# Grouped-query attention: row maxima of the later heads moved among the key-major products, probability sums split over two engines, and results written one step later in two other stages

## The diff under test

In grouped-query attention the query-major part keeps heads 0 and 1; the scores of the other heads are made in pieces of up to 512 keys, in a ring of two banks (6 and 7), among the key-major work of pairs 0 and 1. The output sums use banks 4 and 5 for every pair, and ScalarE copies them to SBUF. One half of the additions of probabilities goes to GpSimd. The reciprocal is cut in four. In neighbourhood attention the result of tile n-1 is written after the maximum of tile n+2. In the HGRN stage `out(lvl - 1)` moves from the end of a level to its middle.

```diff
@@ -1504,7 +1504,9 @@
                     inverse(n)
                     if n + 2 < N:
                         negmax(n + 2)
-                    result(n)
+                    if n:
+                        result(n - 1)
+                result(N - 1)
                 for b in (0, 2):
                     dve.wait_ge(s_yt.h, s_yt.at(b + 1))
                     nc.vector.tensor_copy(yb[:, b], y_banks(b)).then_inc(s_yd.h, 1)
...
@@ -1555,6 +1558,31 @@
             slot_of[("ctx_out", b)] = len(slot_of)
     slot_of[("total", PAIRS - 1)] = len(slot_of)
     n_slots = len(slot_of)
+
+    def pieces(h):
+        return [("piece", h, t, i) for t in range(n_t) for i in range(3 if t < SEQ // P else 1)]
+
+    def rows(h):
+        return [("row", h, i, 0) for i in range(n_b)]
+    second = pieces(1)
+    prologue = pieces(0) + second[:12] + rows(0) + second[12:] + rows(1)
+    ring, beside = list(prologue), {}
+    for b in range(PAIRS - 1):
+        heads = 2 * b + 2, 2 * b + 3
+        for kt in range(TT):
+            todo = {5: rows(heads[0]), 9: rows(heads[1])}.get(kt, [])
+            if kt < 8:
+                ps, part = pieces(heads[kt // 4]), kt % 4
+                todo = todo + ps[len(ps) * part // 4:len(ps) * (part + 1) // 4]
+            beside[b, kt] = list(range(len(ring), len(ring) + len(todo)))
+            ring += todo
+    piece_no, row_no = {}, {}
+    for e, entry in enumerate(ring):
+        (piece_no if entry[0] == "piece" else row_no)[e] = len(piece_no if entry[0] == "piece" else row_no)
+    last_piece = {h: max(e for e, x in enumerate(ring) if x[:2] == ("piece", h)) for h in range(HEADS)}
+
+    def ring_bank(e):
+        return 6 + e % 2
...
         def adds(g):
-
             return g // TT * (TT - 1) + max(g % TT, 1)
+
+        def add(e, op, done, b, kt, half):
+            g = b * TT + kt
+            e.wait_ge(s_p.h, s_p.at(slot_of[("score", b, kt, half)] + 1))
+            n = b * (TT - 1) + kt - 1
+            if kt > 1:
+                e.wait_ge(done.h, done.at(n))
+            elif b:
+                e.wait_ge(s_u.h, s_u.at(slot_of[("total", b - 1)] + 1))
+            first = pt[:, (g - 1) % 3, half] if kt == 1 else acc[:, half]
+            op.tensor_tensor(acc[:, half], first, pt[:, g % 3, half], ALU.add).then_inc(done.h, 1)
 
         with nc.Block() as block:
             @block.sync
...
@@ -1643,6 +1676,10 @@
                     if h == 1:
                         pool.wait_ge(s_qlo.h, s_qlo.at(1))
                     nc.gpsimd.tensor_tensor(qs[low, h], qraw[low, h % 3, 0:tokens], qs[low, h].bitcast(F32), ALU.subtract).then_inc(s_qlo.h, 1)
+                pool.wait_ge(s_qlo.h, s_qlo.at(HEADS))
+                for b in range(PAIRS):
+                    for kt in range(1, TT):
+                        add(pool, nc.gpsimd, s_addp, b, kt, 1)
 
...
@@ -1656,20 +1693,32 @@
                     act.wait_ge(s_qhi.h, s_qhi.at(h + 1))
                     nc.scalar.copy(qm[0:HD, h], qs[0:HD, h].bitcast(F32)).then_inc(s_qm.h, 1)
 
-                def rows(h):
-                    for i, (t0, t1) in enumerate(batches):
-                        n = h * n_b + i
-                        act.wait_ge(s_mr.h, s_mr.at(n + 1))
-                        nc.scalar.copy(qm[HD:HD + 2, h, t0 * P:t1 * P], k.psum[HD:HD + 2, 6 + n % 2, 0:(t1 - t0) * P]).then_inc(s_row.h, 1)
+                def row(e):
+                    _, h, i, _ = ring[e]
+                    t0, t1 = batches[i]
+                    act.wait_ge(s_ring.h, s_ring.at(e + 1))
+                    nc.scalar.copy(qm[HD:HD + 2, h, t0 * P:t1 * P], k.psum[HD:HD + 2, ring_bank(e), 0:(t1 - t0) * P]).then_inc(s_row.h, 1)
+
+                def rows_among(es):
+                    for e in es:
+                        if ring[e][0] == "row":
+                            row(e)
+
+                def out_copy(b):
+                    act.wait_ge(s_pv.h, s_pv.at((b + 1) * TT))
+                    if b:
+                        act.wait_ge(s_o.h, s_o.at(b))
+                    nc.scalar.copy(ob[:], out_ps).then_inc(s_oc.h, 1)
                 keys(0)
                 queries(0)
                 keys(1)
                 queries(1)
                 queries(2)
-                for h in range(HEADS):
-                    rows(h)
-                    if h + 3 < HEADS:
-                        queries(h + 3)
+                queries(3)
+                rows_among(range(len(prologue) - n_b))
+                queries(4)
+                rows_among(range(len(prologue) - n_b, len(prologue)))
+                queries(5)
...
                     u = slot_of[("total", b)]
                     if b:
-                        act.wait_ge(s_inv.h, s_inv.at(b))
+                        act.wait_ge(s_inv.h, s_inv.at(4 * b))
                     take(u, tot[:], slot(u).rearrange("p a t -> p (a t)"), ACT.Copy)
                 for b in range(PAIRS):
                     for kt in range(TT):
                         g = b * TT + kt
+                        rows_among(beside.get((b, kt), []))
                         if g >= 3:
                             act.wait_ge(s_pv.h, s_pv.at(g - 2))
-                            act.wait_ge(s_add.h, s_add.at(2 * adds(g - 3)))
+                            act.wait_ge(s_add.h, s_add.at(adds(g - 3)))
+                            act.wait_ge(s_addp.h, s_addp.at(adds(g - 3)))
+                        if kt == 0 and b:
+                            out_copy(b - 1)
                         for half in range(2):
                             u = slot_of[("score", b, kt, half)]
                             take(u, pt[:, g % 3, half], slot(u).rearrange("p a t -> p (a t)"))
@@ -1698,43 +1751,39 @@
                         if b:
                             act.wait_ge(s_co.h, s_co.at(b))
                         take(u, oc[:], slot(u)[:, :, 0:CTX], ACT.Copy)
+                out_copy(PAIRS - 1)
                 total(PAIRS - 1)
 
...
-                def scores(w):
-                    h, t = divmod(w, n_t)
-                    if t == 0:
+                def entry(e):
+                    kind, h, t, i = ring[e]
+                    if e >= 2 and e - 2 in piece_no:
+                        pe.wait_ge(s_pc.h, s_pc.at(piece_no[e - 2] + 1))
+                    elif e >= 2:
+                        pe.wait_ge(s_row.h, s_row.at(row_no[e - 2] + 1))
+                    if kind == "row":
+                        pe.wait_ge(s_lo2.h, s_lo2.at(h + 1))
+                        t0, t1 = batches[t]
+                        for q in range(t0, t1):
+                            ins = nc.tensor.matmul(k.psum[HD:HD + 2, ring_bank(e), (q - t0) * P:(q - t0 + 1) * P], nb2[:, h, q], k.ident[:], start=True, stop=True)
+                        ins.then_inc(s_ring.h, 1)
+                        return
+                    if t == 0 and i == 0:
                         pe.wait_ge(s_qlo.h, s_qlo.at(h + 1))
                         pe.wait_ge(s_qz.h, s_qz.at(h + 1))
                         if h == 0:
                             pe.wait_ge(s_one.h, s_one.at(2))
                         pe.wait_ge(s_qm.h, s_qm.at(h + 1))
                         pe.wait_ge(s_klo.h, s_klo.at(kv(h) + 1))
-                    if w >= 2:
-                        pe.wait_ge(s_nb.h, s_nb.at(w - 1))
                     toks = slice(t * P, (t + 1) * P)
...
-                    at = keys_of(t)[0][0]
-                    for t0, tn in keys_of(t):
-                        nc.tensor.matmul(score_set(w)[:, t0 - at:t0 - at + tn], qs[:, h, toks], khi[:, kv(h), t0:t0 + tn], start=True, stop=False)
-                        ins = nc.tensor.matmul(score_set(w)[:, t0 - at:t0 - at + tn], qm[:, h, toks], kx[:, kv(h), t0:t0 + tn], start=False, stop=True)
-                    ins.then_inc(s_s.h, 1)
-
-                def turn_max(h):
-                    pe.wait_ge(s_lo2.h, s_lo2.at(h + 1))
-                    for i, (t0, t1) in enumerate(batches):
-                        n = h * n_b + i
-                        if n >= 2:
-                            pe.wait_ge(s_row.h, s_row.at(n - 1))
-                        for t in range(t0, t1):
-                            ins = nc.tensor.matmul(k.psum[HD:HD + 2, 6 + n % 2, (t - t0) * P:(t - t0 + 1) * P], nb2[:, h, t], k.ident[:], start=True, stop=True)
-                        ins.then_inc(s_mr.h, 1)
-                for w in range(HEADS * n_t):
-                    scores(w)
-                    if w % n_t == 3 and w >= n_t:
-                        turn_max(w // n_t - 1)
-                turn_max(HEADS - 1)
-                pe.wait_ge(s_nb.h, s_nb.at(HEADS * n_t))
+                    t0, tn = keys_of(t)[i]
+                    out = k.psum[:, ring_bank(e), 0:tn]
+                    nc.tensor.matmul(out, qs[:, h, toks], khi[:, kv(h), t0:t0 + tn], start=True, stop=False)
+                    nc.tensor.matmul(out, qm[:, h, toks], kx[:, kv(h), t0:t0 + tn], start=False, stop=True).then_inc(s_ring.h, 1)
+                for e in range(len(prologue)):
```

(134 more changed lines are left out.)

## The computation

```python
HEAD_DIM, GQA_HEADS, GQA_KV_HEADS, NA_HEADS, HG_HEADS = 64, 6, 2, 6, 4
HG_CHUNK = 64; SEQ, CTX_LEN, DEPTH = 1024, 256, 2

def attend(q, k, v):        # grouped-query attention
    s = jnp.einsum('bqkgd,bskd->bkgqs', q, k) * (q.shape[-1] ** -0.5)
    p = jax.nn.softmax(s.astype(jnp.float32), axis=-1)
    return jnp.einsum('bkgqs,bskd->bqkgd', p, v)

# neighbourhood attention: a query row of the grid reads an 8 x 16 window with a bias, and all context keys
s_loc = jnp.einsum('bchd,bcijhd->bhcij', qr, kg) + bias
s_ctx = jnp.einsum('bchd,blhd->bhcl', qr, k_c)
p = jax.nn.softmax(jnp.concatenate([s_loc.reshape(...), s_ctx], -1), axis=-1)

# HGRN2, per chunk of 64 tokens
pair = jnp.where(incl, jnp.exp(jnp.minimum(diff, 0.0)), 0.0)
att = jnp.einsum('bhtk,bhsk,bhtsk->bhts', qc, kc, pair)
o = jnp.einsum('bhts,bhsv->bhtv', att, vc) + jnp.einsum('bhtk,bhkv->bhtv', qc * jnp.exp(cum), s)
```

## Where the time went without the edit

| | us |
|---|---|
| measured, median of 3 (lowest to highest) | 4240.18 (4238.06 to 4243.66) |
| profiled execution: its time / its span | 4241.93 / 4240.5 |
| PE / DVE / ACT / POOL busy in the span | 3715.3 / 1757.7 / 1067.3 / 208.5 |
| first query-major score (L1719), layer 0 | at 651.7 |
| first key-major score (L1750), layer 0 | at 750.3 |
| L1827, layer 1 (window 2870 to 2964), 48 wide maxima: busy / idle before | 69.4 / 13.0 |
| reciprocal of the totals, 128x1024 (L1838), each | 6.55 |
| VectorE addition of probabilities, 128x1024 (L1863), each | 1.22 |

### One profiled run, no edit

How to read it: one execution, slowest core, us unless ns; L and a number is a source line. 1 busy time by engine, 2 the same in 40 slices (tenths; PEclk the granted TensorE clock), 3 DMA queues, 4 the chain that set the end, 5 groups by cost and what they waited for, 6 DMA issues and landing times. The chain is left out here.

```text
span 4240.5 us, 52173 instructions
## 1 busy us (share of the span) xinstructions
PE 3715.3 (88%) x22306; PEld 3001.3 (71%) x22306; DVE 1757.7 (41%) x1933; ACT 1067.3 (25%) x1473; POOL 208.5 (5%) x118
## 2 busy tenths in 40 slices
PE   5999467979897999999997799567978969999997
PEld 3888345458775888888886688445468758888886
DVE  3112667555424232323225212667655343333334
ACT  2000332446314111111113200322556141111113
POOL 0000003003000000000000000003012000000000
PEclk7999779989898999999998899779989989999998
DMA  7433532031422111111113522431041311211111
GB/s 237 97 86 102 200 110 59 7 102 47 148 64 66 43 32 30 45 45 30 30 35 99 142 88 83 166 113 46 11 115 56 106 40 45 59 45 45 55 37 42
DMA packets 294823, 318.72 MB, mean 75 GB/s; under 512 B 42398, under 2 KB 261130, under 8 KB 294410
## 3 DMA queue, kind: packets, MB, share of 16 engines
q1 hardware_dynamic: 269034, 267.43, 21.1%
q0 software_dynamic: 6912, 30.15, 2.3%
q10 hardware_dynamic: 18720, 18.88, 1.4%
HBM read 247.78 MB, written 71.59 MB: 75 GB/s over the span
## 5 line engine op out<-in xcount | busy, mean ns | idle before, releaser
L511 PE MATMUL psum<-h_hi,f_whi 128*128 128x512 f32 (+1 forms) x1760 | 481.8, 371 | 43.0 <-DVE f_wlo L1134 43.0
L511 PE MATMUL psum<-h_hi,f_wlo 128*128 128x512 f32 (+1 forms) x1760 | 480.9, 371 | 0.0
L511 PE MATMUL psum<-h_lo,f_whi 128*128 128x512 f32 (+1 forms) x1760 | 480.8, 371 | 0.0
L511 PE MATMUL psum<-h_hi,w_hi 128*128 128x512 f32 (+1 forms) x1392 | 368.6, 368 | 86.5 <-DVE w_lo L656 54.5
L511 PEld LDWEIGHTS psum<-h_hi,f_whi 128*128 128x128 f32 x1760 | 308.5, 188 | 102.3 <-DVE f_wlo L1134 43.5
L1140 DVE SCALAR_TENSOR_TENSOR y<-psum,mods,y 128x1024 f32<-128x1024 f32 (+1 forms) x264 | 260.4, 1014 | 257.9 <-PE psum L511 257.0
L511 PE MATMUL psum<-h_lo,w_hi 128*128 128x512 f32 (+1 forms) x1392 | 366.6, 366 | 0.0
L511 PE MATMUL psum<-h_hi,w_lo 128*128 128x512 f32 (+1 forms) x1392 | 366.0, 366 | 0.0
L511 PEld LDWEIGHTS psum<-h_lo,f_whi 128*128 128x128 f32 x1760 | 308.3, 188 | 58.9
L511 PEld LDWEIGHTS psum<-h_hi,f_wlo 128*128 128x128 f32 x1760 | 308.1, 188 | 58.8
L511 PEld LDWEIGHTS psum<-h_hi,w_hi 128*128 128x128 f32 x1392 | 239.3, 190 | 133.5 <-issue 29.0
(11 more groups left out here) (268 smaller groups left out, 5278.1 us busy)
## 6 DMA issues: line engine op xcount, KB each, us to landing
f_raw<-in_w_ffn_in SPq DMA_DIRECT2D x88, 512.0 KB, 6.1
ada_w<-in_w_ada SPq DMA_DIRECT2D x30, 1024.0 KB, 10.9
w_raw<-in_w_in SPq DMA_DIRECT2D x48, 512.0 KB, 5.3
proj_cm<-lin_stage POOLq DMA_DIRECT2D x38, 640.0 KB, 4.2
f_raw<-in_w_ffn_out SPq DMA_DIRECT2D x44, 512.0 KB, 3.8
ada_w<-in_w_ada ACTq DMA_DIRECT2D x18, 1024.0 KB, 5.7
na_qk<-proj_cm SPq DMA_DIRECT2D x48, 320.0 KB, 8.0
hg_pj<-proj_cm SPq DMA_DIRECT2D x20, 640.0 KB, 9.3
```

What stands on the lines that cost most here:

```text
L511: ins = nc.tensor.matmul(out[:, t0:t0 + tn], w, h[:, t0:t0 + tn], start=start and n == 0, stop=stop and n == 2)
```

## On the chip

The kernel needs nearly the same time, 0.18% less.

The kernel takes 4236.1 us (4225.63 to 4241.19) where the one before took 4243.6 us on the same chips: a ratio of 0.9982, 95% interval 0.9976 to 0.9988. That is 7.5 us; 38 us were forecast.

The account below looks back on a forecast made before the run. TensorE was taken to bound grouped-query attention's key-major part, with VectorE near its limit in the query-major part. Savings of 16 + 16 + 6 = 38 us gave 4202 us, range 4168 to 4232.

Parts of the forecast that it names:

- 16 us from grouped-query attention: Grouped-query attention: query-major savings less key-major additions, net 10 us in layer 0 and 6 in layer 1.
- the price of the moved work in the key-major part: Key-major part: 32 moved tiles add 45 us, less perhaps 8 filling waits, plus 6 to 8 for stalls, pieces, copy.
- That TensorE bounds the key-major part: Key-major part: TensorE sets the pace, busy 132.66 of 135 us, against 68 for ScalarE and 85 for VectorE.
- That the key-major part grows by 43 to 45 us a layer: Key-major part: 45 us of moved TensorE work, less perhaps 8, plus 6 to 8, in each layer.
- 1.4 us of TensorE a tile: Moved score tiles: each was taken to need 1.4 us of TensorE work, 45 us for 32 tiles.
- The filling: Key-major part: perhaps 8 us of moved work fills TensorE's waits, 26.9 us ahead of the score loads.
- That the query-major part saves 56 and 50 us: Query-major part: four of six heads leave; layer 0 falls from 98.6 to 42 us, layer 1 saves about 50.
- The 2.2 us for a tile of short pieces: Query-major part: the sixteen remaining tiles, each three short pieces in two banks, take an estimated 2.2 us a tile.
- VectorE gives half of its additions to GpSimd and stays below TensorE: Key-major part: with half of the additions on GpSimd, VectorE stays less busy than TensorE; no separate size given.
- That HGRN gains 13 and 3 us: HGRN: masked copies fill VectorE's 5.6 us ScalarE wait, remove most of its 8.8 us TensorE wait; layers 0, 1.
- That neighbourhood attention gains 3 us a layer: Neighbourhood attention: VectorE no longer waits for each product, but only 7.3 us of ScalarE's time hung on maxima.
- That the queue may stall at the ring, 4262 us: Two-bank ring: late VectorE stalls the in-order TensorE queue 0.3 us on some 200 pieces, 60 us; slower had chance 0.07.

## Looking back

### Why the prediction was wrong

The change made the kernel 7.5 us faster, not 38. Forecast were 16 us from grouped-query attention, 16 from HGRN and 6 from neighbourhood attention. **The main cause is in grouped-query attention: its change alone makes the kernel 27.7 us slower (4272.5 against 4244.9 us), and that uses up most of what the other two edits bring, 22.6 us (HGRN alone, 4222.3 us) and 16.2 us (neighbourhood attention alone, 4228.7 us).** The three add up to 11.1 us, the whole change measured 7.5; their intervals are wider than the difference.

**The step that failed is the price of the moved work in the key-major part. It was put at 45 us a layer, less 8 that fill waits, plus 6 to 8 for ring stalls and small work, so 43 to 45 us; it measured 61.7 us in layer 0 and 56.4 in layer 1.** A second one fell short: the query-major part of layer 0 saved 44.9 us where 56 were forecast.

Why the stage loses is shown by the kernel with all six heads' pieces left in the query-major part (4276.3 us against 4244.6). Scores cut into single-bank pieces in two banks took 65 us more there over both layers than wide tiles in two sets of three banks (136.1 and 117.0 us against 98.6 and 89.3). Moving four heads among the key-major products won back only 41 us of it.

- **That TensorE bounds the key-major part: right, and it decided the case.** Its matmul record was busy for 132.66 of 135 us before the change, and without a gap in the middle of layer 1:

```profile
2971.00:3004.00 33.00, 33.00 (x137) 15.83 (x138) 20.27 (x18) 16.61 (x18) 0.00 (x0) 1.00 0.00 1
```

- **That the key-major part grows by 43 to 45 us a layer: wrong, 61.7 and 56.4 us.** In layer 1:
  - The matmuls of the pieces take 2.34 us a key tile (6.25 us with never more than two pieces in a row, less 3.91), 37 us in 16 tiles. That they are paid in full is seen from their spacing: eight of 512 columns at 0.23 us and four of 256 at 0.12 are 2.3 us. The forecast had 45 less 8, the same 37, by two errors that cancel: 1.4 us of TensorE a tile was too much (1.17), and nothing was filled.
  - The filling did not happen. I read 26.9 us of idle weight load as free time of TensorE, while the weight load was busy for only 15.83 of the 33.00 us above and the matmul record beside it for all of them.
  - The row turns were left out. Each moved head's maxima are turned by 16 small matmul records, and a key tile with them takes 5.74 us without any piece, so 1.8 us a head, 7 us a layer (more in layer 0, with context tiles).
  - What is left of the 56.4 us, some 12, is waiting, at the ring above all (2 of it is the extra length of pair 1's tiles with the reciprocal); 6 to 8 were put down for ring stalls and all else. The third piece in a row waits for VectorE, 0.8 us in a key tile (7.05 against 6.25 us). With never three in a row, layer 1's part went from 190.3 to 184.2 us, but layer 0's from 204.5 to 206.5, and the kernel took 4232.9 us against 4244.9.
- **That the query-major part saves 56 and 50 us: 44.9 and 48.2.** The 2.2 us for a tile of short pieces was right: 2.11 us at full clock, and 2.86 at the granted clock of 0.50 at which the first tiles of both layers ran. In layer 0 two things had no term in the sum. The granted clock was 0.79 over the 53.7 us of what is left; before, it was 1.00 from 654 us on. And between heads 0 and 1 two tiny VectorE operations, 0.16 and 0.17 us elsewhere, took 2.41 and 2.73 us while GpSimd prepared the next queries (the rows stand at the end). TensorE, which waited for the maxima behind them, stood idle for 5.3 us at a stretch, and the granted clock was 0.64 from 666 to 671 us. The four other kernels with these pieces in a ring of two banks show both operations stretched too, to between 1.7 and 3.2 us. No run takes this away, so how the 11 us divide is not shown.
- **"VectorE gives half of its additions to GpSimd and stays below TensorE": right on average, not in every tile.** With all additions on VectorE the kernel took 4247.6 us against 4244.6, about 10 us more than with the split. In pair 1, where the quarters of the reciprocal (1.7 us each) fall among maxima, key tiles still took up to 10.2 us in layer 1 and 11.0 in layer 0. There VectorE is the busier of the two, as layer 0's tiles of 8.78 and 9.12 us show (the stretch, then TensorE's matmul, its weight load, VectorE):

```profile
779.59:788.36 8.77, 6.76 (x30) 4.00 (x28) 7.74 (x11) 2.05 (x2) 2.36 (x1) 1.00 0.00 1
788.36:797.49 9.13, 6.92 (x32) 4.31 (x31) 8.33 (x12) 2.05 (x2) 2.35 (x1) 1.00 0.01 2
```

- **That HGRN gains 13 and 3 us: 13.5 and 6.0, by half of the reason.** The masked copies did fill the wait for ScalarE (5.6 to 0.2 us; with the HGRN edit alone 2.1). The wait for TensorE fell little (8.8 to 7.1 us, and 6.3 with the edit alone), against the forecast that most of it goes. The time that TensorE's matmul record stood idle ahead of a level's scores until a masked copy ended fell from 61.4 to 26.9 us in both layers, and the granted clock from 455 to 535 us rose from 0.76 to 0.83. The preparation behind gave 4.8 us back in layer 0 (48.4 to 53.2).
- **That neighbourhood attention gains 3 us a layer: 13.3 and 0.3 with that edit alone.** The direct gain is 0.71 us at five places where one head's context tiles meet the next head, 3.6 us. The rest goes with the clock: four stretches at 0.50, 23.8 us together, are gone, and the stage's granted clock is 1.00 instead of 0.93. This was not foreseen. The Trainium skill (TensorE: Matmul & The Clock Gate, "What's actually happening") says that the clock is gated by how busy TensorE has been; the trace agrees, with 0.93 before and 1.00 after the waits were taken out. The nearly 8 us over the forecast are luck, and without them the miss would have been larger.
- **That the queue may stall at the ring, 4262 us: the mechanism came, at a smaller price.** It was named as the way to a slower kernel at 0.3 us a piece. In layer 1 it is some 12 us for 96 moved pieces, 0.12 each.

The forecast's own terms for layer 0 (56 saved, 44 added) give 12 us, where the sum took 10; nothing hangs on it.

What stays open: what a deeper ring would give, and what the reciprocal costs in pair 1. Its quarters fall in the tiles above, where VectorE is busy for 7.74 of 8.77 and 8.33 of 9.13 us, but no run took the reciprocal away.

### What to carry to other kernels

Before moving work under another stage, look at the matmul record itself, and not at the weight load's idle time: a stage with 33.00 of 33.00 us busy had nothing to fill, the moved matmuls cost what they cost back to back, and the move was worth only what the work wasted in its old place. Count the banks that the moved work keeps: tiles of three banks cut into pieces that share two cost 65 us before any of it was moved. Where the granted clock is below 1.00, a small wait taken out can be worth more than its length (3.6 us of waits here, 13.3 us of time); put a term for it in the sum. And a tiny VectorE operation on TensorE's path is not tiny while GpSimd works: 0.17 us became 2.73.

### What the runs showed of the hardware

A VectorE addition of 128x1024 from SBUF, 1.22 us as a rule, took 3.40 us in the middle of pair 2 while GpSimd ran its own addition, and the multiplication of the output just before took 3.42 us instead of 1.22. Starts and durations in us, VectorE and then GpSimd, of the kernel after:

```profile
860.47 3.42 DVE L1920 TENSOR_TENSOR gq_y<-out_raw,totals_inv 128x1024 f32<-128x1024 f32 x1
863.81 4.73 DVE L1636 TENSOR_TENSOR prob_sums<-prob_sums,probs 128x1024 f32<-128x1024 f32 x2
```

```profile
859.74 3.06 POOL L1636 TENSOR_TENSOR prob_sums<-prob_sums,probs 128x1024 f32<-128x1024 f32 x1 [1.29 <-ACT probs L1725]
863.67 2.46 POOL L1636 TENSOR_TENSOR prob_sums<-prob_sums,probs 128x1024 f32<-128x1024 f32 x1 [0.86 <-ACT probs L1725]
```

The second row holds two additions in 4.73 us. The Trainium skill (SBUF — State Buffer, "Terms") calls the port pair that the two engines share an exclusive lock, held for the full instruction, so that the other one blocks. The trace agrees in these places: each of the two VectorE operations starts behind a GpSimd addition and ends 1.1 us after it, a little less than the 1.22 us that it takes alone. With all additions on VectorE, so that GpSimd does not add, both take 1.22 us. These two lie in pair 2, where the key tiles stayed at 3.91 us, and cost nothing.

The same is seen where it did cost, between heads 0 and 1 of layer 0's query-major part. VectorE's negation of 128x2 and subtraction of 128x10 end within 0.03 us of the ends of GpSimd's two operations on 64x1280, in the kernel after:

```profile
663.09 2.41 DVE L1891 TENSOR_SCALAR neg_max<-piece_max 128x2 f32<-128x2 f32 x1
...
665.74 2.73 DVE L1895 TENSOR_TENSOR neg_max_parts<-neg_max,neg_max_parts 128x10 f32<-128x10 f32 x1
```

```profile
662.02 3.45 POOL L1674 TENSOR_SCALAR query_raw<-query_raw 64x1280 f32<-64x1280 f32 x1
665.56 2.89 POOL L1678 TENSOR_TENSOR query_hi_lo<-query_raw,query_hi_lo 64x1280 fp32r<-64x1280 f32 x1
```

Matmuls of 512 columns in the key-major scores, each with a new weight load, started 0.23 us apart in the kernel after (median in layer 1), and those of 256 columns in the pieces 0.12.
